# Gate and up of the SwiGLU FFNs with features as rows, in a kernel of three transformer blocks on one Trainium2 core

### What is the reference?

```python
def swiglu(x, w_gate, w_up, w_down):
    return (jax.nn.silu(x @ w_gate) * (x @ w_up)) @ w_down

h = h + 0.5 * swiglu(rmsnorm(h, ffn1_norm[i]), ffn1_w_gate[i], ffn1_w_up[i], ffn1_w_down[i])
...
h = h + 0.5 * swiglu(rmsnorm(h, ffn2_norm[i]), ffn2_w_gate[i], ffn2_w_up[i], ffn2_w_down[i])
```

```python
def conv_ffn(u, w_up, conv_w, conv_b, w_down):
    hdn = causal_dwconv(u @ w_up, conv_w) + conv_b
    gate, val = jnp.split(hdn, 2, axis=-1)
    return (jax.nn.silu(gate) * val) @ w_down
```

### Which lines change?

In ffn0 and ffn1 groups 1 to 10 of gate and up are made as in the convolution FFNs: weights held, 256 tokens streamed, `gate_or_up(n, q, j, c)` in bank 4+2q+j with features as rows. `pe_hidden_turn` and the semaphore `hid_turn` go. Silu then reads the bank of gate and the product the bank of up, `hp` already has features as rows, and `hidh` and `hidl` are split from it in SBUF. Group 0 keeps its matmuls (tokens as rows, banks 4 and 5), but its rows are now copied to SBUF by ACT and DVE and turned by `pe_rows_turn` in eight blocks. Since the turned blocks go back to banks 4 and 5, PE waits there for both copies before the first block.

```diff
+        def rows_bank(n, t):
+
+            return bank(t if n >= 2 else 4 + t)
...
-            elif k == 3 and n >= 2:
+            elif k == 3:
                 last.then_inc(*steps.did("pe", f"{X}.row0"))
...
-            nc.scalar.activation(first_rows[:, 0, :], bank(0), ACT.Copy).then_inc(*steps.did("act", f"ffn{n}.copied0"))
+            nc.scalar.activation(first_rows[:, 0, :], rows_bank(n, 0), ACT.Copy).then_inc(*steps.did("act", f"ffn{n}.copied0"))
...
-            nc.vector.tensor_copy(first_rows[:, 1, :], bank(1)).then_inc(*steps.did("dve", f"ffn{n}.copied1"))
+            nc.vector.tensor_copy(first_rows[:, 1, :], rows_bank(n, 1)).then_inc(*steps.did("dve", f"ffn{n}.copied1"))
...
         def pe_rows_turn(pe, n):
 
+            if n < 2:
+                pe.wait_ge(*after(f"ffn{n}.copied1"))
             for t in range(NT):
                 pe.wait_ge(*after(f"ffn{n}.copied{t}"))
...
-                    if n < 2:
-                        for t in range(NT):
-                            tok = slice(t * P, t * P + P)
-                            last = three(bank(4 + 2 * q + t), xh[:, kc, tok], xl[:, kc, tok], wh[:, kk, :], wl[:, kk, :],
-                                         start=(kc == 0), stop=(kc == KC - 1))
-                        continue
                     for c in range(2):
                         for j in range(2):
                             col = slice(256 * j + 128 * c, 256 * j + 128 * c + 128)
...
-        def pe_hidden_turn(pe, n, g, q):
-
-            pe.wait_ge(hp_ready, g + n * GROUPS + 1)
-            for c in range(2):
-                for t in range(NT):
-                    last = nc.tensor.transpose(hidden_columns(q)[:, c, t * P:t * P + P], hp[:, q, t, c * P:c * P + P], ident)
-            last.then_inc(hid_turn, 1)
...
-            early = {2: lambda: pe_zero_sums(pe)}
-            if n >= 2:
-                early[0] = lambda: pe_rows_turn(pe, n)
+            early = {0: lambda: pe_rows_turn(pe, n), 2: lambda: pe_zero_sums(pe)}
...
-                nc.scalar.activation(sg[:, q], psum[:, 4 + 2 * q:6 + 2 * q, 0:256], ACT.Silu).then_inc(sg_ready, 1)
+                nc.scalar.activation(sg[:, q], bank(4 + 2 * q).rearrange("p (c t) -> p c t", c=2), ACT.Silu).then_inc(sg_ready, 1)
...
-            if n < 2:
-                act.wait_ge(hid_turn, g + n * GROUPS + 1)
-            else:
-                act.wait_ge(hp_ready, g + n * GROUPS + 1)
+            act.wait_ge(hp_ready, g + n * GROUPS + 1)
...
-            nc.scalar.activation(hidh[:, q], hidden_columns(q) if n < 2 else hp[:, q], ACT.Copy).then_inc(hid_hi, 1)
+            nc.scalar.activation(hidh[:, q], hp[:, q], ACT.Copy).then_inc(hid_hi, 1)
```

More of the change, by code:

```diff
@@ L159, in build @@
         hp_ready = sem("hp_ready")
-        hid_turn = sem("hid_turn")
         hid_hi = sem("hid_hi")
@@ L897, in pe_rows_piece @@
                 kc = 2 * k + kk
-                last = three(bank(t if n >= 2 else 4 + t), xh[:, kc, tok], xl[:, kc, tok], wh[:, kk, :], wl[:, kk, :],
+                last = three(rows_bank(n, t), xh[:, kc, tok], xl[:, kc, tok], wh[:, kk, :], wl[:, kk, :],
                              start=(kc == 0), stop=(kc == KC - 1))
@@ L955, in pe_gate_up @@
                     after_piece[k]()
-        def hidden_columns(q):
-            return bank(4 + 2 * q).rearrange("p (c t) -> p c t", c=2)
-        def pe_hidden_turn(pe, n, g, q):
-            pe.wait_ge(hp_ready, g + n * GROUPS + 1)
-            for c in range(2):
-                for t in range(NT):
-                    last = nc.tensor.transpose(hidden_columns(q)[:, c, t * P:t * P + P], hp[:, q, t, c * P:c * P + P], ident)
-            last.then_inc(hid_turn, 1)
         def pe_down(pe, n, g, q, p, i, pieces=(0, 1)):
@@ L985, in body @@
                     first = isinstance(i, int) and half == 0
-                    between = dict(early) if first else {}
-                    if n < 2:
-                        between[1] = lambda: pe_hidden_turn(pe, n, i * 2 + half, half)
+                    between = early if first else {}
                     pe_gate_up(pe, n, i * 2 + half + 1, (half + 1) % 2, q, i, between)
@@ L993, in pe_ffn @@
             for m in range(2):
-                between = {1: lambda: pe_hidden_turn(pe, n, GROUPS - 3 + m, m)} if n < 2 else {}
-                pe_gate_up(pe, n, GROUPS - 2 + m, 1 - m, b + 4 * m, 0, between)
+                pe_gate_up(pe, n, GROUPS - 2 + m, 1 - m, b + 4 * m, 0)
             pe_down(pe, n, GROUPS - 3, 0, b + 8, 0)
-            if n < 2:
-                pe_hidden_turn(pe, n, GROUPS - 1, 0)
             pe.wait_ge(hid_lo, n * GROUPS + GROUPS - 1)
@@ L1013, in act_hidden @@
             first = isinstance(g, int) and g == 0
-            if first and n >= 2:
+            if first:
                 act.wait_ge(*after(f"ffn{n}.columns"))
@@ L1038, in dve_hidden @@
                 dve.wait_ge(sg_ready, g + G0 + 1)
-                nc.vector.tensor_tensor(hp[:, q], psum[:, 4 + 2 * q:6 + 2 * q, 256:512], sg[:, q], ALU.mult)\
+                nc.vector.tensor_tensor(hp[:, q], bank(5 + 2 * q).rearrange("p (c t) -> p c t", c=2), sg[:, q], ALU.mult)\
                     .then_inc(hp_ready, 1)
@@ L1059, in act_hid_hi @@
         def act_hid_hi(act, n, g, q, p, i):
-            if n < 2:
-                act.wait_ge(hid_turn, g + n * GROUPS + 1)
-            else:
-                act.wait_ge(hp_ready, g + n * GROUPS + 1)
+            act.wait_ge(hp_ready, g + n * GROUPS + 1)
             if not (isinstance(g, int) and g < 2):
                 act.wait_ge(used, p - 6 + 2 * RING * i)
-            nc.scalar.activation(hidh[:, q], hidden_columns(q) if n < 2 else hp[:, q], ACT.Copy).then_inc(hid_hi, 1)
+            nc.scalar.activation(hidh[:, q], hp[:, q], ACT.Copy).then_inc(hid_hi, 1)
         def dve_hid_lo(dve, n, g, q):
             dve.wait_ge(hid_hi, g + n * GROUPS + 1)
-            nc.vector.tensor_tensor(hidl[:, q], hidden_columns(q) if n < 2 else hp[:, q], hidh[:, q].bitcast(F32), ALU.subtract)\
+            nc.vector.tensor_tensor(hidl[:, q], hp[:, q], hidh[:, q].bitcast(F32), ALU.subtract)\
                 .then_inc(hid_lo, 1)
@@ L1082, in body @@
                         split_hi(act, q + k, i=i)
-                        if early == 4 and k == 1 and n >= 2:
+                        if early == 4 and k == 1:
                             act_first_row(act, n)
```

### What did one profiled run look like?

One profiled execution on the slowest core, in us unless ns is written; L12 is line 12 of the kernel. 1 busy time (PEld: TensorE's weight loads), 2 busy tenths in 40 slices (PEclk: granted clock), 3 DMA queues, 4 the chain that ended last, 5 costly groups with the idle time before them and its releaser, 6 DMA issues. The chain is left out here.

```text
span 1241.2 us, 19172 instructions
## 1 busy us (share of the span) xinstructions
PE 1223.5 (99%) x7409; PEld 1073.8 (87%) x7409; DVE 841.0 (68%) x1124; ACT 677.8 (55%) x987; POOL 50.9 (4%) x81
## 2 busy tenths in 40 slices
PE   8999999999999999999999999999999999999998
PEld 6888888887888888889988799999899887999997
DVE  5555457778654446757866777766868988766666
ACT  6344446464543335656635765554876657655455
POOL 0400000010000000101300000000000000000000
PEclk9999999999999999999999999999999999999999
DMA  9965555425655556544322565555553326555620
GB/s 337 270 221 177 174 199 171 137 72 167 198 173 171 195 203 203 172 153 134 139 69 86 197 210 171 172 173 198 195 196 105 117 92 214 176 175 192 203 102 35
DMA packets 139303, 209.14 MB, mean 168 GB/s; under 512 B 9941, under 2 KB 101331, under 8 KB 139234
## 3 DMA queue, kind: packets, MB, share of 16 engines
q1 hardware_dynamic: 136256, 199.39, 47.9%
q0 software_dynamic: 2832, 8.74, 2.5%
q10 hardware_dynamic: 146, 0.07, 0.0%
HBM read 207.12 MB, written 1.05 MB: 168 GB/s over the span
## 5 line engine op out<-in xcount | busy, mean ns | idle before, releaser
L297 DVE TENSOR_TENSOR wlo<-raw,whi 128x1024 fp32r<-128x1024 f32 (+1 forms) x380 | 443.5, 1209 | 47.0 <-ACT whi L292 46.1
L292 ACT ACTIVATE whi<-raw 128x1024 fp32r<-128x1024 f32 (+1 forms) x380 | 377.0, 1042 | 44.5 <-PE psum L307 44.1
L305 PE MATMUL psum<-whi,xh 128*128 128x512 f32 (+1 forms) x688 | 274.7, 399 | 3.6 <-DVE wlo L297 2.4
L305 PE MATMUL psum<-xh,whi 128*128 128x256 f32 (+1 forms) x944 | 268.2, 284 | 0.0
L307 PE MATMUL psum<-whi,xl 128*128 128x512 f32 (+1 forms) x688 | 267.0, 388 | 0.0
L306 PE MATMUL psum<-xl,whi 128*128 128x256 f32 (+1 forms) x944 | 266.9, 283 | 0.0
L307 PE MATMUL psum<-xh,wlo 128*128 128x256 f32 (+1 forms) x944 | 266.9, 283 | 0.0
L306 PE MATMUL psum<-wlo,xh 128*128 128x512 f32 (+1 forms) x688 | 266.5, 387 | 0.0
L306 PEld LDWEIGHTS psum<-xl,whi 128*128 128x128 f32 (+1 forms) x944 | 179.4, 190 | 1.3
L305 PEld LDWEIGHTS psum<-xh,whi 128*128 128x128 f32 (+1 forms) x944 | 179.4, 190 | 1.3
L307 PEld LDWEIGHTS psum<-xh,wlo 128*128 128x128 f32 (+1 forms) x944 | 179.4, 190 | 0.4
(11 more groups left out here) (360 smaller groups left out, 1169.7 us busy)
## 6 DMA issues: line engine op xcount, KB each, us to landing
raw<-in_ffn_w_up SPq DMA_DIRECT2D x131, 512.0 KB, 5.1
raw<-in_ffn_w_down SPq DMA_DIRECT2D x88, 512.0 KB, 4.4
raw<-in_ffn_w_gate SPq DMA_DIRECT2D x43, 512.0 KB, 4.7
raw<-in_c_w_in SPq DMA_DIRECT2D x32, 512.0 KB, 4.7
raw<-in_ab_w_in SPq DMA_DIRECT2D x28, 512.0 KB, 4.9
raw<-in_w_in SPq DMA_DIRECT2D x18, 512.0 KB, 4.5
raw<-in_w_out SPq DMA_DIRECT2D x8, 512.0 KB, 4.2
raw<-in_ple_w_gate SPq DMA_DIRECT2D x8, 512.0 KB, 4.3
```

The lines of the kernel that those rows point to most:

```text
L292: nc.scalar.activation(hi, r, ACT.Copy).then_inc(hi_done, 1)
L297: nc.vector.tensor_tensor(lo, r, hi.bitcast(F32), ALU.subtract).then_inc(lo_done, 1)
L305: nc.tensor.matmul(pe_out, sh, mh, start=start, stop=False, skip_group_check=True)
```

### How fast was the old version?

| | us |
|---|---|
| median of three runs | 1244.52 |
| lowest, highest | 1243.08, 1249.32 |
| the profiled execution, its own time | 1243.0 |
| its span, first to last instruction | 1241.2 |
| PE busy in the span | 1223.5 (99%) |
| DVE, ACT busy | 841.0 (68%), 677.8 (55%) |

### Faster or slower?

Change in run time: +0.43%.

The changed kernel takes 1248.8 us as the median of 20 executions (1247.52 to 1251.95), the kernel before 1244.05 us over 20 (1242.84 to 1249.32). The ratio is 1.0043, with an interval of 1.0037 to 1.0049. Seven of the 20 ran at a mean granted clock of 0.997; they are 1250.23 us and more, the other 13 have a median of 1248.6.

The account below looks back on a forecast made before the run. The prediction took PE's stream (busy 99%) as the bound: gate and up +12.6 us, passages +0.5, four-block turns -10.6, eight-block turns +1.7, sum +4.2; on 1243.8 this gave 1248.0 us, range 1245.0 to 1252.0.

### What carries over to other kernels?

Where TensorE is full from end to end, compare two forms by the distance between starts of a matmul of each form, taken from a stage that already runs it, and leave out whatever the change frees on engines that PE doesn't wait for. Removing transposes is worth only their own time in the stream (here 0.48 us a group), and a form that streams half as many columns past each held block pays for twice the loads (0.63 us a group here). Before two profiles are compared, cut them at landmarks: half of the 8.7 us between these two came from stages that the change never touched.

### What did the runs show of the hardware?

- In float32 products of split operands, back to back at full clock, a stream of 512 columns costs 0.2267 us; one of 256 costs 0.120 us with 128 columns held, whether weights or tokens, and 0.1135 us with 64 weight columns held.
- Four 128 by 128 transposes cost 0.48 us in a stream of 512-column matmuls and 0.44 in one of 256, eight together 0.87 in the latter; some 0.1 us of it is the slower start of the first product behind them.
- PEld can read as busy for a whole stretch in which the streams are the limit (10.89 of 10.90 us with 64 columns held).
- The granted clock fell to about half (0.57 over 8 us) behind a wait of 0.77 us in some executions and stayed at full in others, with the same waits to the hundredth. It cost 3.1 and 2.95 us in the two traces that show it.
